# Prompt attention with compressed, selected and window branches: values as the stationary operand, denominators summed on GpSimd

**Trace summary.** How to read it: one execution, slowest core, us unless ns; L and a number is a source line. 1 busy time by engine, 2 the same in 40 slices (tenths; PEclk the granted TensorE clock), 3 DMA queues, 4 the chain that set the end, 5 groups by cost and what they waited for, 6 DMA issues and landing times. The chain is left out here.

```text
span 3304.1 us, 55145 instructions
## 1 busy us (share of the span) xinstructions
PE 3146.9 (95%) x22242; PEld 2953.1 (89%) x22242; DVE 1809.9 (55%) x2709; ACT 1098.2 (33%) x1983; POOL 1627.0 (49%) x1048
## 2 busy tenths in 40 slices
PE   8999988899999999999999998999899999999998
PEld 8999967799999999998887687788759999999998
DVE  5973167626655677772012254555555755576775
ACT  5320155323333433341001234233232433343334
POOL 4444223445777778773221122111104577777775
PEclk9999989999999999999999999899999999999999
DMA  4122323231444554424132323000132244464431
GB/s 152 39 85 64 90 54 74 51 109 49 150 141 142 188 187 143 147 81 152 55 107 72 92 45 63 8 6 8 53 126 91 88 148 143 143 230 138 141 125 68
DMA packets 336849, 334.49 MB, mean 101 GB/s; under 512 B 72285, under 2 KB 257135, under 8 KB 336180
## 3 DMA queue, kind: packets, MB, share of 16 engines
q1 hardware_dynamic: 331068, 330.52, 31.8%
q10 hardware_dynamic: 5528, 0.45, 0.1%
HBM read 226.28 MB, written 95.83 MB: 97 GB/s over the span
## 5 line engine op out<-in xcount | busy, mean ns | idle before, releaser
L2334 PE MATMUL ps<-u_r,wslots_r 128*128 128x272 f32 x5400 | 702.1, 289 | 6.0 <-ACT hn L2465 2.5
L2334 PEld LDWEIGHTS ps<-u_r,wslots_r 128*128 128x128 f32 x5400 | 688.2, 189 | 7.8 <-issue 4.5
L2334 PE MATMUL ps<-hn_r,wslots_r 128*128 128x272 f32 x2856 | 516.8, 290 | 4.8 <-ACT u L2465 4.5
L2334 PE MATMUL ps<-low_r,wslots_r 128*128 128x272 f32 x2544 | 474.4, 288 | 3.9 <-POOL wslots_r L2558 1.9
L2334 PEld LDWEIGHTS ps<-hn_r,wslots_r 128*128 128x128 f32 x2856 | 420.5, 190 | 5.5 <-issue 4.7
L2669 DVE TENSOR_TENSOR xT<-xT,ps 128x544 f32<-128x544 f32 x448 | 314.6, 716 | 181.6 <-PE ps L2334 181.3
L2334 PEld LDWEIGHTS ps<-low_r,wslots_r 128*128 128x128 f32 x2544 | 379.3, 189 | 5.0 <-POOL wslots_r L2558 2.5
L1816 PE MATMUL ps<-hn_r,wslots_r 128*128 128x364 f32 (+1 forms) x1392 | 272.2, 329 | 0.6 <-DVE Z L2019 0.6
L2558 POOL TENSOR_TENSOR wslots_r<-rawm,wslots_r 128x512 fp32r<-128x512 f32 x150 | 226.9, 1517 | 73.1 <-ACT wslots_r L2447 73.1
L2558 POOL TENSOR_TENSOR wslots_r<-rawn,wslots_r 128x512 fp32r<-128x512 f32 x128 | 200.0, 1567 | 93.6 <-ACT wslots_r L2447 93.5
L1816 PEld LDWEIGHTS ps<-hn_r,wslots_r 128*128 128x128 f32 x1392 | 235.5, 188 | 4.7 <-issue 1.8
(11 more groups left out here) (731 smaller groups left out, 6280.1 us busy)
## 6 DMA issues: line engine op xcount, KB each, us to landing
hidden_rows<-u SPq DMA_DIRECT2D x112, 272.0 KB
u<-hidden_rows SPq DMA_DIRECT2D x56, 544.0 KB, 4.0
low<-hidden_rows SPq DMA_DIRECT2D x32, 544.0 KB, 4.6
hidden_rows<-hn SPq DMA_DIRECT2D x64, 272.0 KB, 2.0
rawm<-in_w_down SPq DMA_DIRECT2D x64, 256.0 KB
raw<-in_w_in_even SPq DMA_DIRECT2D x28, 512.0 KB, 3.5
rawm<-in_w_up SPq DMA_DIRECT2D x56, 256.0 KB
hidden_rows<-low SPq DMA_DIRECT2D x48, 272.0 KB, 2.1
```

The source lines that it names most:

```text
L2334: m = pe.matmul(acc(i)[:, c], r32(w), r32(moved[:, qw * c:qw * (c + 1)]), start=start, stop=stop, skip_group_check=True)
```

**Old kernel.**

| what | value |
|---|---|
| time, median of 3 runs (lowest to highest) | 3303.87 us (3303.82 to 3304.84) |
| profiled execution: its own time / its span | 3305.94 us / 3304.1 us |
| TensorE busy | 3146.9 us, 95% |
| VectorE busy | 1809.9 us, 55% |
| GpSimd busy | 1627.0 us, 49% |
| ScalarE busy | 1098.2 us, 33% |
| mean granted TensorE clock | 0.976 |

**Task.**

```python
o_c = jnp.einsum('bgrqn,bngd->bqgrd', pc, vc)
...
p_s = masked_softmax(jnp.einsum('bqgrd,bgqkd->bgrqk', q, ks) * scale + bias_s, (dist_s >= 0)[:, :, None])
o_s = jnp.einsum('bgrqk,bgqkd->bqgrd', p_s, vs)
...
p_w = masked_softmax(jnp.einsum('bqgrd,bkgd->bgrqk', q, kw) * scale + bias_w, mask_w)
o_w = jnp.einsum('bgrqk,bkgd->bqgrd', p_w, vw)
return gates[..., 0:1] * o_c + gates[..., 1:2] * o_s + gates[..., 2:3] * o_w
```

**Modification.** The values become the stationary operand, 64 columns wide. The exponentials of two heads (256 columns) stream into the lower 64 output partitions, those of the other two into the upper 64. A branch's result then has the head dimension on its partitions, and it goes straight into its place: the transposes and ScalarE's copies are gone. GpSimd adds up the exponentials of a branch; one more pair of matmuls for each branch, with ones as the stationary operand, makes the denominators. VectorE brings these to rows with a transpose, divides and weighs there, and spreads them again with a second transpose. The exponentials have four buffers instead of three, each branch has its own PSUM bank, and a branch of several steps is closed two steps later. Before the steps GpSimd copies the gates to the new order in 32 small copies.

```diff
+PROBS = 4
...
+    size = {(u, k): branch_last[(u, k)] - branch_first[(u, k)] + 1 for u in range(U) for k in kinds}
...
+            close_at[branch_last[(u, k)] if size[(u, k)] == 1 else min(branch_last[(u, k)] + 2, N)].append((u, k))
...
+            def denominator(u, kind, of, r):
+                for x in (0, 1):
+                    mm = pe.matmul(out(kind)[half(x), 2 * P:4 * P], C["ones"][0:r, 0:64], heads(of, x), start=True, stop=True, skip_group_check=True)
+                mm.then_inc(pe_.sem, pe_.mark(("den", u, kind)))
...
-                v = (V["cmp"][0:r] if kind == "cmp" else V[kind][:, kt])[:, HD * g:HD * g + 2 * HD]
-                for h in range(4):
-                    mm = pe.matmul(out(u, kind)[:, h, :], prob[0:r, n % 3, P * h:P * (h + 1)], v,
-                                   start=(n == branch_first[(u, kind)] and h == 0), stop=(n == branch_last[(u, kind)]), skip_group_check=True)
+                v = (V["cmp"][0:r] if kind == "cmp" else V[kind][:, kt])[:, HD * g:HD * (g + 1)]
+                for x in (0, 1):
+                    mm = pe.matmul(out(kind)[half(x), 0:2 * P], v, heads(prob[0:r, n % PROBS, :], x),
+                                   start=(n == branch_first[(u, kind)]), stop=(n == branch_last[(u, kind)]), skip_group_check=True)
                 mm.then_inc(pe_.sem, pe_.mark(("pv", n)))
-
-            def blend(u):
...
-                for x in range(2):
-                    t = pe.transpose(MISC[:, P * x:P * (x + 1)], mixq[:, u % 2, 2 * x:2 * x + 2, :].rearrange("p r d -> p (r d)"), C["ident"][:])
...
+                for b in close_at[n]:
+                    if size[b] > 1:
+                        need(pool_, ("sum", branch_last[b]))
+                        denominator(*b, sum_of[b], P)
...
-                    if n >= 3:
-                        need(pe_, ("pv", n - 3))
-                    nc.scalar.activation(prob[0:r, n % 3, :], S(n)[0:r], ACT.Exp).then_inc(act_.sem, act_.mark(("exp", n)))
+                    if n >= PROBS:
+                        v = n - PROBS
+                        need(pe_, ("den",) + steps[v][0:2] if size[steps[v][0:2]] == 1 else ("pv", v))
+                        if v in added:
+                            need(pool_, ("sum", added[v]))
+                    nc.scalar.activation(prob[0:r, n % PROBS, :], S(n)[0:r], ACT.Exp).then_inc(act_.sem, act_.mark(("exp", n)))
...
+            def sum_up(n):
...
+                nc.gpsimd.tensor_tensor(to, first_, prob[:, n % PROBS, :], ALU.add).then_inc(pool_.sem, pool_.mark(("sum", n)))
...
-                step(("sum", u, kind), V_.tensor_scalar(cf, o[:, :, HD * (1 - g)], 1e-30, None, ALU.max))
-                need(dve_, ("sum", u, kind))
+                step(("cols", u, kind), V_.transpose(cols, o[:, 2 * P:4 * P]))
+                need(dve_, ("cols", u, kind))
+                step(("den", u, kind), V_.tensor_scalar(cf, cols.rearrange("p (c b) -> p c b", b=32)[:, :, 0], 1e-30, None, ALU.max))
...
+                step(("rows", u, kind), V_.transpose(rows2.rearrange("p (c b) -> p c b", b=32), cf.unsqueeze(2).to_broadcast([P, 8, 32])))
+                need(dve_, ("rows", u, kind))
+                if u:
+                    need(pool_, ("mixed", u - 1))
+                step(("out", u, kind), V_.tensor_tensor(parts[kind], o[:, 0:2 * P], rows2, ALU.mult))
```

More of the change, by code:

```diff
@@ L3764, in nsa_attention @@
     E, BcT = two([48, 64]), T["BcT"]
-    V = {"sel": rest([P, NC, 3 * HD]), "win": rest([P, NC, 3 * HD]), "cmp": rest([64, 3 * HD])}
+    V = {"sel": rest([P, NC, 2 * HD]), "win": rest([P, NC, 2 * HD]), "cmp": rest([64, 2 * HD])}
     QS, BT, farT = rest([P, 2, NPROMPT]), T["BT"], rest([P, P])
-    prob, mixq, part_out = rest([P, 3, 512]), rest([P, 2, 4, HD]), rest([P, 2, 4, HD])
+    prob, parts = rest([P, PROBS, 512]), {k: rest([P, 2 * P]) for k in ("sel", "win", "cmp")}
+    sums = [rest([P, 512]), rest([P, 512])]
+    cols, rows2, cf, own_gates = rest([P, 2 * P]), rest([P, 2 * P]), rest([P, 8]), rest([P, NC * 48]).rearrange("p (i g j k b) -> p i g j k b", i=NC, g=2, j=3, k=2)
     part, nm, nr = rest([P, 2, 12, 3]), rest([P, 2, 16]), rest([16, 2, P])
-    rec = rest([P, 2, 4])
     rows, raw, swapped, pat, patc, Eraw = nsa_room(mix)
@@ L3792, in nsa_attention @@
     branch_first = {(u, k): min(n for n in range(N) if steps[n][0:2] == (u, k)) for u in range(U) for k in kinds}
-    branches = [(u, k) for u in range(U) for k in kinds]
+    size = {(u, k): branch_last[(u, k)] - branch_first[(u, k)] + 1 for u in range(U) for k in kinds}
+    close_at = {n: [] for n in range(N + 1)}
+    for u in range(U):
+        for k in kinds:
+            close_at[branch_last[(u, k)] if size[(u, k)] == 1 else min(branch_last[(u, k)] + 2, N)].append((u, k))
+    summed = [(u, k) for u in range(U) for k in kinds if size[(u, k)] > 1]
+    sum_of = {b: sums[n % 2] for n, b in enumerate(summed)}
+    add_at = {n: [] for n in range(N + 1)}
+    for u in range(U):
+        add_at[min(N, 1 + max(n for n in close_at for b in close_at[n] if b[0] == u))].append(u)
+    added = {n: max(n, branch_first[b] + 1) for b in summed for n in range(branch_first[b], branch_last[b] + 1)}
     tops = []
@@ L3806, in nsa_attention @@
     at_step = {n: [] for n in range(-1, N)}
-    turn_step, prep_step, mix_step = {}, {}, {}
+    turn_step, prep_step = {}, {}
     for u in range(U):
@@ L3818, in nsa_attention @@
         prep_step[first[u - 2] + 1] = u
-    for u in range(U):
-        mix_step[min(last[u] + 2, N)] = u
     with pr.stage("nsa", steps=["pe", "act", "dve", "pool"],
@@ L3833, in turned_keys, with out, half, heads @@
             return ps[:, 2560:3584] if kind == "win" else ps[:, 0:1024]
-        def out(u, kind):
-            return bank(ps, 5 + branches.index((u, kind)) % 2).rearrange("p (r d) -> p r d", d=2 * HD)
+        def out(kind):
+            return bank(ps, 5 + kinds.index(kind))
+        def half(x):
+            return slice(64 * x, 64 * x + 64)
+        def heads(t, x):
+            return t.rearrange("p (k x t) -> p x k t", x=2, t=P)[:, x]
         def query(u, other):
@@ L3860, in _ @@
             for kind, src in (("sel", kv[:, :, 384:512]), ("win", win[:, :, P:2 * P])):
-                for g in (0, 1):
-                    sp.dma_start(V[kind][:, :, 2 * HD * g:2 * HD * g + HD], src[:, :, HD * g:HD * (g + 1)]).then_inc(s["v"], 16)
+                sp.dma_start(V[kind], src).then_inc(s["v"], 16)
             def copy_keys(g):
@@ L3869, in _ @@
             for g in (0, 1):
-                sp.dma_start(V["cmp"][1:64, 2 * HD * g:2 * HD * g + HD], T["vcP"][:, g, :]).then_inc(s["vc"], 16)
+                sp.dma_start(V["cmp"][1:64, HD * g:HD * g + HD], T["vcP"][:, g, :]).then_inc(s["vc"], 16)
             double(1)
@@ L3936, in turn @@
                     need(dve_, ("nr", u - 1))
-                for v in mixed[:1]:
-                    need(act_, ("mix", v))
+                for v in compressed[:1]:
+                    need(dve_, ("out", v, "cmp"))
                 pe.transpose(MISC[0:16, 0:P], nm[:, u % 2, :], C["ident"][:]).then_inc(pe_.sem, pe_.mark(("nr", u)))
                 turned.insert(0, u)
+            def denominator(u, kind, of, r):
+                for x in (0, 1):
+                    mm = pe.matmul(out(kind)[half(x), 2 * P:4 * P], C["ones"][0:r, 0:64], heads(of, x), start=True, stop=True, skip_group_check=True)
+                mm.then_inc(pe_.sem, pe_.mark(("den", u, kind)))
             def values(n):
@@ L3945, in values @@
                 r = 8 * i + 8 if kind == "cmp" else P
-                x = branches.index((u, kind))
                 need(act_, ("exp", n))
-                if n == branch_first[(u, kind)] and x >= 2:
-                    need(dve_, ("out",) + branches[x - 2])
-                v = (V["cmp"][0:r] if kind == "cmp" else V[kind][:, kt])[:, HD * g:HD * g + 2 * HD]
-                for h in range(4):
-                    mm = pe.matmul(out(u, kind)[:, h, :], prob[0:r, n % 3, P * h:P * (h + 1)], v,
-                                   start=(n == branch_first[(u, kind)] and h == 0), stop=(n == branch_last[(u, kind)]), skip_group_check=True)
-                mm.then_inc(pe_.sem, pe_.mark(("pv", n)))
-            def blend(u):
[L3957 to L3961, removed]
-                for x in range(2):
-                    t = pe.transpose(MISC[:, P * x:P * (x + 1)], mixq[:, u % 2, 2 * x:2 * x + 2, :].rearrange("p r d -> p (r d)"), C["ident"][:])
-                t.then_inc(pe_.sem, pe_.mark(("mix", u)))
-                mixed.insert(0, u)
-            mixed, turned = [], []
+                if n == branch_first[(u, kind)]:
+                    if u:
+                        need(dve_, ("out", u - 1, kind))
+                    if kind == "cmp":
+                        for v in turned[:1]:
+                            need(dve_, ("nr", v))
+                        compressed.insert(0, u)
+                v = (V["cmp"][0:r] if kind == "cmp" else V[kind][:, kt])[:, HD * g:HD * (g + 1)]
```

(82 more changed lines are left out.)

**Estimate beforehand.** The prediction took TensorE to bound the attention: value products -41 us, transposes -6 us, denominators +27 us, net -20 us (at best about -62 us), taken as -28 us. It forecast 3276 us, range 3245 to 3310, with 0.77 for faster.

**Effect.** New time over old: 1.0197, so slower.

The changed kernel takes 3367.22 us (3365.39 to 3380.3) against 3304.36 us: ratio 1.0197, interval 1.0174 to 1.0219. It is 63 us slower.

What follows compares the result with a forecast made beforehand.

Steps and rivals of the forecast that it cites:

- VectorE has slack: Attention stage: VectorE, which waits 57.9 us for the exponentials, was said to have room for two added transposes a branch.
- 36 us for the two transposes: VectorE's closes of branches: two transposes of 256 columns a branch, about 48 x 0.75 us, by its 0.425 us product.
- TensorE's saving: Attention: cheaper value products and dropped transposes, less added denominators, net -20 us, at best about -62 us, taken as -28 us.
- matmuls in the two column halves overlap: TensorE's value products: alternating 64-wide halves overlap, 0.069 us a record against 0.139 us, from a line in the same type.
- the 41 us that the value products were to save: TensorE's value products in the attention: 0.28 us saved in each of 148 steps, at best 0.56 us each, 83 us.
- 27 us were forecast: TensorE's 48 added denominator pairs: 0.55 to 0.6 us each where they follow another pair, 27 us in all.
- 6 us for the transposes: TensorE: the 16 x 2 transposes that the change removes save 6 us.
- -28 us: TensorE's net change in the attention, taken between -20 us and at best about -62 us, with more weight on overlap.
- 1.11 and 0.83 us a step: TensorE's value product a step: 1.11 us before, 0.83 us (three quarters) as the likeliest case after; full overlap 0.55 us.
- The strongest way to be slower: Attention: halves don't overlap between full-width neighbours, exponentials wait for GpSimd's sums; denominators cost 53 us, about 3335 us; slower overall 0.14.

**Why the prediction was wrong.**

It forecast 3276 us and the kernel took 3367 us, against 3304 us before. The main cause: the change makes VectorE's close of a branch (the lower bound, the reciprocal, the gates, the final product, and now two transposes) longer, 2.21 us instead of 0.93 us, 61 us over 48 branches, and VectorE had no slack for it. Behind a close in VectorE's program stand the maxima and biases, and the copy that starts the DMA of the next unit's row of maxima; TensorE waits for them, and its clock falls. Shown by taking away: without the two transposes the closes took 57 us instead of 106 us, and the kernel fell from 3367 to 3326 us. Shown again the other way: with two such transposes more in each close of the old kernel, 43 us, TensorE's work untouched, it rose from 3306 to 3338 us.

- **"VectorE has slack": the step that failed.** The prediction saw VectorE idle for much of the stage (57.9 us of it waiting for values) and took that for slack, so it put the added work at nothing. It also sized it too small, at 36 us for the two transposes. They took 0.45 us each, 43 us; the other 18 us are the small operations on 8 columns, of which two took 351 and 338 ns where those on 4 columns had taken 165 and 162 ns. In a run without GpSimd's sums of exponentials the 351 ns were 198 ns. The Trainium skill, GPSIMD Engine Reference, Specifications, tells of contention between the two engines for the SBUF interfaces when a VectorE instruction is in a two-port mode or has two SBUF inputs; the trace agrees for that product, which has two. The lower bound has one input; it went along, 338 ns against 269 ns without the sums, and no run here shows whether it was in a two-port mode.
- **Where the longer close stood.** A selected branch's close stood ahead of the copy that starts the DMA of the next unit's row. TensorE then stood at the unit's first scores, 20.2 us in 12 times against 2.8 us in 3. Moving that one close behind the copy, with the same work, gave 3342 us. In the old kernel the move of its short close to the place ahead of the copy changed nothing (3303 us). With the close moved and the transposes gone together the changed kernel took 3310 us: 57 of the 63 us.
- **TensorE's saving was too large.** That matmuls in the two column halves overlap was right: with full-width operands and the same streamed columns the kernel took 3398 us, 30 us more. But the 41 us that the value products were to save were mis-sized. At full clock the time from the start of a step's values to the start of the next scores was 0.81 us before and 0.58 us after, while the time from the start of the matmul ahead to that of the values went from 0.12 to 0.20 us: 0.15 us a step, 22 us for 148 steps. A pair of denominator matmuls behind the values adds 0.43 us (1.01 instead of 0.58 us), 21 us in 48 branches, where 27 us were forecast; taking these pairs away gave 3351 us, 16 us less. With 6 us for the transposes gone TensorE's net is about -7 us, an estimate from these rows, and not -28 us. The forecast's 1.11 and 0.83 us a step went by busy time, of which a part runs on after the next scores have begun: 1.05 us of it in a step that handed on after 0.81 us. The passages between full width and halves show too: full-width weight loads after the halves stood idle for 0.38 us, marked issue (waiting for nothing that the profile shows), 69.1 us in all against 6.2 us before the same scores in the old kernel. Most of that lies beside matmuls that still run: these scores' own matmuls waited only 2.2 us so marked. The Trainium skill, TensorEngine Tiling (Array Packing), Key Properties, says that a change of tiling mode drains TensorE; the trace agrees, with the 0.38 us, and with 21.6 us left of the 69.1 us when the halves are given up.
- **The strongest way to be slower was another one.** The prediction feared halves without overlap and exponentials that wait for GpSimd's sums, and 3335 us. The halves overlapped, ScalarE waited 1.0 us for the sums, and without them the kernel took 3363 us, 4 us less.
- **The clock.** The prediction has no term for it. From 2100 us on the granted clock was 0.84 against 1.00. It fell to 0.50 (1.2 GHz) behind a stall of 2.29 us, and it was back at 1.00 from 2180 to 2340 us when only the close was moved, although TensorE was then idle for nearly as long in all (42.8 us instead of 46.5 us). So it does not go by the sum of idle time; which stalls bring it down was not settled. One more matmul in each step did not bring it back (0.85) and cost 25 us. What it is worth is an estimate: a mean of 0.83 between the levels 1.00 and 0.50 puts 34% of TensorE's 332.1 us of busy time, 113 us, at the lower one. There the values to the next scores took 1.06 us (from 2111.45 us, at 0.50) instead of 0.58 us, so the lower clock costs 113 x (1 - 0.58 / 1.06) = 51 us, and 11 us by the same working in the old kernel (8% of 305.2 us). Of the 58 us that the attention got longer, then, some 40 us are the clock and 31 us idle time, less some 13 us of TensorE's work. No run raised the clock alone, so this split is not shown by experiment.

**What to carry to other kernels.**

An engine that is idle part of the time has slack only if what stands behind the added work in its program can wait; ask what each instruction delays, above all copies that start a DMA for the next unit. Work taken off the busiest engine and paid for on one that feeds it back in order can lose nearly one for one, and part of the loss can come as a lower clock, where no wait shows it. If such work has to be longer, put it behind the copy: that move of one close was worth 25 us here. Closing every branch a step later, which put the selected closes right ahead of the copy, cost 32 us.

**What the runs showed of the hardware that had not been expected.**

- GpSimd's power on 128x8 elements took 1664 ns, against 245 ns for a lower bound on as many; VectorE's reciprocal of a tile of that size took 203 ns.
- VectorE's product on 8 columns took 351 ns in the mean where GpSimd summed beside it, with a single one of 1.12 us, and 198 ns without the sums.
- A full-width weight load after matmuls in column halves stood idle for 0.38 us at full clock, and a load for the halves after full width for 0.25 us.
- Moving one block of VectorE's work, with TensorE's work unchanged, took 23 us off TensorE's busy time (332.1 to 309.0 us), with the clock at 0.90 instead of 0.83.
